# Bias products later in VectorE's queue, last normalisations several steps at a time, a wait moved, modulation from head 13: a diffusion backbone layer on eight cores

## The edit

In the fifth group and in the context group, pending "convr" entries are taken three at a time and "convt" entries two at a time; the fifth group prepares the context tiles at every second step instead of every fourth; the exponentials of the bias table start one step later. The multiplication with the bias table becomes a step of its own, "pm", which VectorE meets at n for head n, where it met head n + 2 before. The wait for all normalisation steps moves from the scores (n >= 2) to the first value product, and the first scores wait only until the sums have left their banks. The modulation pieces run at n = 13, 20, ... instead of 6, 13, ....

```diff
-        every = max(1, (len(steps) - 1) // max(1, len(prep)))
+        every = 2 if g == len(GROUPS) - 1 else max(1, (len(steps) - 1) // max(1, len(prep)))
         for k, step in enumerate(steps):
             if prep and k % every == 0:
                 out += prep.pop(0)
             out += [step]
-            out += [x for x in conv[:1] if x]
-            conv = conv[1:]
-            if g == len(GROUPS):
-                out += [("eexp", 2 * k + i) for i in range(2) if k < 4]
+            pops = 1
+            if g >= len(GROUPS) - 1 and conv and conv[0] and conv[0][0] in ("convr", "convt"):
+                pops = 3 if conv[0][0] == "convr" else 2
+            out += [x for x in conv[:pops] if x]
+            conv = conv[pops:]
+            if g == len(GROUPS) and k >= 1:
+                out += [("eexp", e) for e in (2 * k - 2, 2 * k - 1) if e < 8]
...
             out += [("qk", n + 2)]
+        out += [("pm", n)]
         if n >= 1:
             out += pv_steps(n - 1)
-        if n >= 6 and n % 7 == 6 and mods:
+        if n >= 13 and n % 7 == 6 and mods:
...
                         q.wait_ge(v_h, NFRONT)
+                        q.wait_ge(v_ln, LN * (NCB - 1) + 3)
...
-                    if n >= 2:
-                        q.wait_ge(v_ln, LN * NCB)
...
                     bank, col = 4 + h // 4, (h % 4) * 65
+                    if n == 0:
+                        q.wait_ge(v_ln, LN * NCB)
                     q.wait_ge(v_pb, n + 1)
...
-                elif kind == "qk":
+                elif kind == "pm":
                     n = step[1]
                     q.wait_ge(a_etab, min(8, n + 1))
                     q.wait_ge(a_ex, n + 1)
```

## The computation

```python
h = modulate(rms_norm(x, g_norm1), sh1, sc1)            # x (4, 4096, 1024)
hc = modulate(rms_norm(ctx, g_norm1), csh1, csc1)       # ctx (4, 256, 1024)
q, k, v, a, g = jnp.split(h @ w_in, SPLITS, axis=-1)    # each 512 wide
k_c, v_c = jnp.split(hc @ w_in[:, 512:1536], 2, axis=-1)
# 8 heads of 64: an 8 x 16 window on the 64 x 64 grid plus 256 context keys, one softmax
p = softmax(concat([q k^T / 8 + bias, q k_c^T / 8]))
y_na = p[..., :n_keys] @ vg + p[..., n_keys:] @ v_c
# convolution group: GLU -> depthwise width 31 -> LayerNorm -> swish
y_cv = silu(layer_norm(depthwise_conv(a * sigmoid(g), conv_w, conv_b), ln_g, ln_b))
x = x + gt1 * (concat([y_na, y_cv]) @ w_out)
h2 = modulate(rms_norm(x, g_norm2), sh2, sc2)
u = depthwise_conv(h2 @ w_up, ffn_w, ffn_b)             # 2 x 2816 wide, width 3
x = x + gt2 * ((silu(gate) * val) @ w_down)
return rms_norm(x, g_final)
```

## Baseline

| | |
|---|---|
| time, median of 3 runs | 1032.14 us (1031.97 to 1033.59) |
| the profiled execution's own time | 1031.02 us |
| span of the profile, slowest core | 1030.0 us |
| busy: PE / DVE / ACT / POOL | 85% / 68% / 52% / 35% |
| chain that ended last: PE / DVE / DMA / ACT / issue | 63% / 12% / 8% / 7% / 7% |
| VectorE busy, 380 to 400 us | 18.88 of 20 us |
| TensorE busy, granted clock, 300 to 310 us | 3.62 of 10 us, 0.50 |
| TensorE busy, granted clock, 500 to 650 us | 142.71 of 150 us, 0.93 to 1.00 |

### Profiler output for the unedited kernel

One profiled execution on the slowest core, in us unless ns is written; L12 is line 12 of the kernel. 1 busy time (PEld: TensorE's weight loads), 2 busy tenths in 40 slices (PEclk: granted clock), 3 DMA queues, 4 the chain that ended last, 5 costly groups with the idle time before them and its releaser, 6 DMA issues.

```text
span 1030.0 us, 20024 instructions; the slowest of 8 cores (1020.7 to 1030.0 us)
## 1 busy us (share of the span) xinstructions
PE 880.1 (85%) x6820; PEld 497.8 (48%) x6820; DVE 703.1 (68%) x1092; ACT 536.3 (52%) x861; POOL 358.4 (35%) x399
## 2 busy tenths in 40 slices
PE   0279999898637787587998999999999999999993
PEld 0234444345326676583544555555555555555541
DVE  4345575665465588563897887976866866776786
ACT  1022333424438688584656555555645555555663
POOL 3012023022011112100004655665655655654773
PEclk9999999999867899899998999999999999999997
DMA  8996144143254855903421507015007007000224
GB/s 167 173 207 158 50 111 108 46 112 72 88 96 65 119 68 66 150 4 104 143 82 27 87 2 123 1 26 98 1 1 123 1 1 123 2 1 1 82 82 164
DMA packets 57028, 80.75 MB, mean 78 GB/s; under 512 B 4449, under 2 KB 41569, under 8 KB 56930
## 3 DMA queue, kind: packets, MB, share of 16 engines
q0 software_dynamic: 40512, 41.75, 26.7%
q1 hardware_dynamic: 16418, 37.73, 12.0%
HBM read 99.38 MB, written 8.39 MB: 105 GB/s over the span
## 4 chain that ended last, share of the span: by engine, by line
PE 63%; DVE 12%; DMA 8%; ACT 7%; issue 7%; POOL 1%; DVEq 0%; another core or an unknown queue 0%; ACTq 0%; POOLq 0%; SPq 0%
PE psbig L676 13%; PE psbig L683 13%; PE psbig L697 13%; PE psbig L488 11%; DMA sb_wm<-w_mod 4%; ACT sb_pT L759 4%; DMA sb_wmS<-w_mod 3%; PE psbig L644 3%; PE psbig L571 3%; PE psbig L604 2%; DVE sb_xm L1030 1%; DVE sb_gl L1018 1%; DVE sb_pT L957 1%; DVE sb_xm L992 1%; ACT sb_gl L794 1%
## 5 line engine op out<-in xcount | busy, mean ns | idle before, releaser
L1106 POOL TENSOR_TENSOR sb_vl<-sb_vl,sb_v 128x410 f32<-128x410 f32 (+1 forms) x110 | 120.9, 1099 | 281.2 <-DVE sb_vl L1024 281.2
L697 PE MATMUL psbig<-sb_wdn,sb_hid 128*128 128x512 bf16 x704 | 167.5, 383 | 9.8 <-POOL sb_hid L1113 8.8
L676 PE MATMUL psbig<-sb_h2T,sb_wupg 128*128 128x412 bf16 (+1 forms) x880 | 172.0, 339 | 1.3 <-DVE sb_gl L1021 1.3
L683 PE MATMUL psbig<-sb_h2T,sb_wupv 128*128 128x412 bf16 (+1 forms) x880 | 171.1, 337 | 0.0
L488 PE MATMUL psbig<-sb_hT,sb_win 128*128 128x512 bf16 (+3 forms) x672 | 134.9, 354 | 12.6 <-DVE sb_hT L873 3.6
L759 ACT ACTIVATE sb_pT<-psbig 128x896 bf16<-128x896 f32 (+1 forms) x136 | 117.2, 903 | 52.6 <-PE psbig L604 48.0
L1113 POOL TENSOR_TENSOR sb_hid<-sb_sl,sb_vl 128x410 bf16<-128x410 f32 (+1 forms) x110 | 133.0, 1209 | 23.1 <-POOL sb_vl L1106 22.8
L794 ACT ACTIVATE sb_gl<-psbig,sb_fcb,sb_fcw 128x410 f32<-128x410 f32 (+1 forms) x110 | 75.7, 689 | 101.5 <-PE psbig L676 101.4
L676 PEld LDWEIGHTS psbig<-sb_h2T,sb_wupg 128*128 128x128 bf16 x880 | 86.1, 98 | 76.0 <-issue 3.6
L1030 DVE TENSOR_TENSOR sb_xm<-psbig,sb_xm 128x1024 f32<-128x1024 f32 x96 | 116.0, 1215 | 6.2 <-PE psbig L697 6.1
L683 PEld LDWEIGHTS psbig<-sb_h2T,sb_wupv 128*128 128x128 bf16 x880 | 86.0, 98 | 67.1
(11 more groups left out here) (133 smaller groups left out, 1184.4 us busy)
## 6 DMA issues: line engine op xcount, KB each, us to landing
sb_xt<-x SPq DMA_DIRECT2D x19, 512.0 KB, 5.2
sb_wm<-w_mod POOLq DMA_DIRECT2D x16, 512.0 KB, 7.1
sb_xr<-x SPq DMA_DIRECT2D x16, 512.0 KB, 3.8
out<-sb_xm SPq DMA_DIRECT2D x16, 512.0 KB, 2.6
sb_wupg<-w_up POOLq DMA_DIRECT2D x4, 1024.0 KB, 11.3
sb_wupv<-w_up POOLq DMA_DIRECT2D x4, 1024.0 KB, 15.5
sb_wdn<-w_down POOLq DMA_DIRECT2D x4, 1024.0 KB, 19.7
sb_bst<-btab SPq DMA_DIRECT2D x8, 448.0 KB, 4.7
```

What stands on the lines that cost most here:

```text
L676: mm = T.matmul(PS[bg][:, 0:no + 2], wupg[s][:, kc, i * 128:(i + 1) * 128], h2T[:, kc, o0:o0 + no + 2], start=(kc == 0), stop=(kc == 7))
L683: mm = T.matmul(PS[bg + 1][:, 0:no + 2], wupv[s][:, kc, i * 128:(i + 1) * 128], h2T[:, kc, o0:o0 + no + 2], start=(kc == 0), stop=(kc == 7))
L697: mm = T.matmul(PS[b0 + half][:, :], hid[:, i, t * 128:(t + 1) * 128], wdn[s][:, i, half * 512:(half + 1) * 512], start=(i == 0), stop=(i ...
L1106: G.tensor_tensor(vl[k][:, 0:no], vl[k][:, 0:no], v2[k][:, 0:no], ALU.add).then_inc(g_va, 1)
```

## Expected

VectorE's in-order queue was to hold TensorE around 250 to 310 us, TensorE to bound the kernel from 465 us; 8.9 + 3.4 + 2 = 14.3 us off 1032.1 gave about 1018 us, 8 in 10 between 1009 and 1025.

## Timing with the edit

Change in run time: -1.2%.

The changed kernel took 1019.98 us, the one before 1032.87 us beside it. Each kernel had one disturbed run (1116.1 and 1080.9 us); without it the medians are 1019.68 us (1018.59 to 1020.29) and 1032.14 us (1031.97 to 1033.59); the ratio of these is 0.988, 95% interval 0.9866 to 0.9894, so 12 us or 1.2% faster. On another chip the same pair gave 0.9883 (0.9866 to 0.9899). The profiled execution's own time was 1018.59 us.

What follows compares the result with a forecast made beforehand.

Steps and rivals of the forecast that it cites:

- The 8.9 us wait goes, since the last normalisation starts some 10 us earlier.: Third score matmul: its wait for the last of the normalisation's 22 steps was to go, 8.9 us off.
- The wait for the query copy moves rather than goes.: Query copy: TensorE's 6.7 us wait was to move to the last block's convolution, counted as 0.
- The scores start 3.4 us earlier.: Start of the attention: scores at about 292.5 instead of 296 us, 3.4 us off, partly from the query preparation wait.
- The hand layout: The prediction's layout of the stretch before the scores, which put their start at about 292.5 us.
- The modulation from head 13 is worth 2 us, one load less ahead of the awaited one.: Modulation loads: one 512 KB load fewer ahead of the one TensorE waited 4.6 us for; counted as 2 us.
- In the attention, gain and loss of the later bias product cancel.: Attention: heads' normalisation freed from two later bias products, bias products with less slack on VectorE; counted as 0 net.
- The clock counts nothing.: TensorE's clock: the change was to gain or lose 0 by it.
- The strongest way to the other side: Attention: bias products after the value product's wait delay 136 heads by 0.15 us, 20 us in all, 1038 us; slower: 0.05.

## Afterwards

### Why the prediction was right, and which of its terms were not

The change makes the kernel 12 us faster, 0.988 of before, where about 14 us (1018 us) were forecast. **The main cause is that the layer normalisation of the last convolution block now ends before the attention begins.** Before, VectorE ended it at 306.2 us, and TensorE's third score matmul waited 8.9 us for it on every core (9.2 on one); after, it ends at 290.9 us, ahead of the first score, and the wait is gone on every core. With this part alone put into the kernel before, it took 0.9913 of the time, 9.0 us less; with this part alone taken out of the changed kernel, it took 0.9954, 7.4 us more than the changed kernel's 0.9883. Differences of two such ratios are good to about 2 us. The modulation that starts later gave 5 to 8 us more, and the later bias product took 5 back.

Point by point:

- *The 8.9 us wait goes, since the last normalisation starts some 10 us earlier.* Right, and it was the largest term of the sum. On core 2, counted from the first matmul of the fifth group of token tiles, the normalisation started at 42.5 instead of 52.0 us, and in larger pieces it took 15.1 instead of 20.2 us.
- *The wait for the query copy moves rather than goes.* Right: it was 6.7 us, and the same engine now waits 6.6 us in front of the last block's convolution, for the same chain of VectorE steps.
- *The scores start 3.4 us earlier.* Wrong. From the first matmul of the fifth group to the first score it took 60.9 us before and 61.2 us after, as the median of eight cores (59.7 to 62.2, and 60.9 to 62.4). The hand layout saw that the context copies stand behind normalisation steps, and left out what this does to TensorE: it waited 5.3 us for a context key copy, and its next 16 matmuls then took 6.5 us at a granted clock of 0.59 (286 to 293 us), mostly the lower of the clock's two levels, where before they took 4.6 us at 0.83. The Trainium skill, "TensorE: Matmul & The Clock Gate", Part 1, has two states, full and half rate, the lower one after idling. The rows agree: between 280 and 286 us, just before, TensorE had been busy 0.67 of 6 us.
- *The modulation from head 13 is worth 2 us, one load less ahead of the awaited one.* The sign was right, the size was not, and the reason at best in part. It is worth 5.3 us: with the modulation from head 6 alone put back, the kernel took 0.9934 and TensorE waited 2.3 to 7.2 us for a modulation load on each core. GpSimd issues all these loads from one queue, and one that must wait for a product of TensorE (25.8 us before the change) holds back those behind it. Before, the output weights (2 x 1024 KB, some 19 us to land) stood behind such a load and went out at 321.75 us, into the time in which the next modulation load was needed; with the modulation starting after them they went out at 296.05 us and had landed by about 319 us, while the next modulation load, issued at 315.73 us, landed in 8.2 us and was not waited for. That the weights and not the one load are the cause is read from the queue; no run moves them alone.
- *In the attention, gain and loss of the later bias product cancel.* Wrong: it costs 5 to 6 us. With every product back at its old place the changed kernel went from 0.9883 to 0.9832, and with the old order at only 34 of 136 heads, those where VectorE also scales the output weights, to 0.9829. What was gained by it, the wait of the transposes for the normalised heads (about 4 us before, 1.1 after), bought nothing: with every product back it is 3.7 to 4.3 us again, in the faster kernel.
- *The clock counts nothing.* Not quite: on core 3 the granted clock in 300 to 310 and 310 to 320 us was 0.50 and 0.67 before, 0.68 and 0.97 after. No run gives this part a price of its own.

The strongest way to the other side was that the bias products, once behind a wait for the value product, fall back where VectorE also scales the output weights. It happened, in that stretch, and cost 5 to 6 us, not 20. One step of the changed kernel shows how. VectorE, 357 to 362 us:

```profile
357.84 0.49 DVE L962 TENSOR_TENSOR sb_pT<-sb_pT,sb_Etab 128x640 bf16<-128x640 bf16 x1
359.11 0.42 DVE L854 TENSOR_TENSOR sb_gt2b<-psbig,sb_gt2b 128x256 f32<-128x256 f32 x1 [0.78 <-PE psbig L514]
359.45 0.41 DVE L983 TENSOR_TENSOR sb_wout<-sb_wout,sb_gt1b 128x256 bf16<-128x256 bf16 x1
359.89 0.73 DVE L954 COPY sb_qB<-sb_qT 64x512 bf16<-64x512 bf16 x1
360.85 0.48 DVE L956 MEMSET sb_qT<- 64x512 bf16 x1 [0.23 <-DVE sb_qB L954]
361.37 0.49 DVE L962 TENSOR_TENSOR sb_pT<-sb_pT,sb_Etab 128x640 bf16<-128x640 bf16 x1
```

TensorE, 355 to 375 us:

```profile
359.44 0.44 PE L607 MATMUL psbig<-sb_qB,sb_kT 128*128 128x128 bf16 x5
...
362.20 0.31 PE L620 MATMUL psbig<-sb_vaug,sb_pT 128*128 128x65 bf16 x5 [2.21 <-DVE sb_pT L962]
```

Between one bias product and the next stand the wait for the modulation row, its addition, a piece of the weight scaling, the query copy and the clearing: 3.5 us from start to start. The old order had multiplied two heads ahead by then; the new one has none in hand, and TensorE stands 2.2 us. "DVE: scalar operands, raw-bit mode, write accounting and state across instructions" of the Trainium skill, section 5, calls VectorE's queue "one in-order queue"; the rows agree, as nothing in this stretch is overtaken.

The sum: forecast -8.9 - 3.4 - 2 + 0 = -14.3 us. The kernels that were measured give a way from before to after, one part at a time: the normalisation part -9.0 us (0.9913), then the modulation with the moved wait -8.4 us (0.9832), then the later bias product +5.3 us (0.9883), -12.1 us in all. So the total was near for a reason that is partly luck: 3.4 us for an earlier start that didn't come and 5.3 us that the bias product costs were missed, and against them the modulation was counted some 6 us too low.

The way through the parts matters. With the late bias product in place the modulation was worth 5.3 us and not 8.4; and the late product, which cost 5.3 us beside the later modulation, cost 2.2 us beside the old one (0.9934 less 0.9913, the moved wait included). The difference of 3 us is no larger than the noise of the four ratios that it is made of. The traces point the same way: from 345 to 390 us TensorE waited 5.0 to 6.9 us for bias products with the modulation from head 6, and 8.4 to 10.2 us in the changed kernel. That the moved wait has a share is unlikely: with the normalisation early and the wait at its old place, no core's trace shows time lost at it.

### What to carry to other kernels

An engine's queue is a list of promises: before a step that waits for another engine, put whatever others will need soon. That decided all three parts here, for the normalisation (9 us), for a large load behind one that waits (5 to 8 us) and for the bias product (5 us, the wrong way). When an operation is moved later to free a wait, read its slack in the stretch where its engine has most to do, not from the mean: here 34 of 136 heads carried the cost. When a wait is removed by working in larger pieces, lay out what the pieces delay, and give TensorE's clock a price behind each new wait: here the 16 matmuls behind a wait of 5.3 us took 1.9 us longer.

### What the hardware showed that was not expected

VectorE's copy of 64x512 bf16 took 0.29 us as a rule, but up to 1.02 us in the changed kernel (0.52 before). The 0.73 us copy at 359.89 us above ran while GpSimd issued a load and, at its end, began to clear the other half of the same buffer:

```profile
359.65 0.87 POOL L1079 DMA_DIRECT2D sb_wm<-w_mod  x1 [6.94 <-PE psbig L514]
360.52 0.56 POOL L1087 MEMSET sb_qB<- 64x512 bf16 x1
```

The longest began beside two such clearings, before the next loads were issued:

```profile
295.12 1.02 POOL L1087 MEMSET sb_qB<- 64x512 bf16 x2
```

```profile
295.27 1.02 DVE L954 COPY sb_qB<-sb_qT 64x512 bf16<-64x512 bf16 x1
```

In the two traces, all nine copies of more than 0.3 us (7 of 17 after, 2 of 17 before) ran while GpSimd issued a load or cleared memory, and none of the others did. No run takes one of the two away, so the cause stays open. TensorE also stands 2 to 12 us in all between 296 and 455 us for nothing that the profile names, on every core of every kernel of this study, most of it at 400 to 430 us; in the traces of before and after the DMA engines are fully busy there with the first MLP weights. It differs from core to core and blurs the comparison of single traces.
